# Two feed-forward layers with seven-product matmuls: when a gate's partial copies may overwrite their buffers, and how the hidden chunks are cut into parts

## The edit

Each copy of a gate waits for the block that reads the buffer it overwrites, not for all blocks of the step. The parts go from 2, 3, 3, 3 steps to 3, 3, 3, 2 (6, 6, 6, 4 chunks), and an out unit group comes one step later. The second and third low blocks are made at the same point, the fourth one item earlier. In the second pass, the differences that the next pass's norm blocks need are taken after the updates of chunks 3, 5 and 7 instead of after each odd one. The logarithms of the recurrence's decay move from ahead of the layer loop to step 4 of the first pass of each layer. The loads of past forgets move from after the first pass to behind the load of its last "up" unit, with a wait for an out unit.

```diff
-PART_STEPS = ((0, 1), (2, 3, 4), (5, 6, 7), (8, 9, 10))
+PART_STEPS = ((0, 1, 2), (3, 4, 5), (6, 7, 8), (9, 10))
+LAST = 9
+SUMS_BEHIND = {3: (0,), 5: (1,), 7: (2, 3)}
...
-        if s in (2, 5, 8):
-            units += [("out", s // 3, v) for v in range(4)]
+        if s in (3, 6, 9):
+            units += [("out", s // 3 - 1, v) for v in range(4)]
...
                     if kind == "up":
                         load(S[name], n, L, 0, (w1, 0, KD, s * 256 + FFN, 256))
+                        if name == "ffn1" and s == STEPS - 1:
+                            past_forgets(L)
...
             def past_forgets(L):
-                st, k = S["ffn1"], 2 * len(FFN_UNITS) - 1
+                st, k = S["ffn1"], 2 * FFN_UNITS.index(("out", 2, 3))
                 wait_apart(sp, filled[st.slot(k)], st.turn(k, L) + 1)
...
-                past_forgets(L)
                 pr = S["pair"]
...
-            def buffers_free(st, f, n, L):
+            def buffers_free(st, f, n, m, L):
                 kind, s, v = FFN_UNITS[n]
-                if kind == "out" and v == 0:
+                if kind == "out" and v == 0 and m == 0:
                     act.wait_ge(mov_ready, blocks_ready(L, f, PART_STEPS[s][-1], 4))
-                elif kind == "gate" and FFN_UNITS[n - 1][0] == "out":
+                elif kind == "gate" and m == 1 and FFN_UNITS[n - 1][0] == "out":
                     act.wait_ge(freed[st.slot(2 * n - 2)], st.turn(2 * n - 2, L) + 1)
-                elif kind == "gate" and 0 < s <= 8:
-                    act.wait_ge(mov_ready, blocks_ready(L, f, s - 1, 4))
-                elif kind == "gate" and s > 8:
-                    act.wait_ge(a_ready, L * 12 + (6 * f + 2 * (s - 8)))
+                elif kind == "gate" and m < 2 and 0 < s <= LAST:
+                    act.wait_ge(mov_ready, blocks_ready(L, f, s - 1, (1, 3)[m]))
+                elif kind == "gate" and m < 2 and s > LAST:
+                    act.wait_ge(a_ready, L * 8 + (4 * f + 2 * (s - LAST - 1) + m + 1))
...
-                if m == 0:
-                    buffers_free(st, f, n, L)
+                buffers_free(st, f, n, m, L)
...
                 elif m == 1:
                     moving_lo(f, s - 1, 2, M_T2, M_T3 + 1, two(tmp[2][:, 0:N]), L)
+                    moving_lo(f, s - 1, 3, M_B21, M_B22 + 1, two(tmp[5][:, 0:N]), L)
                 elif m == 2:
-                    moving_lo(f, s - 1, 3, M_B21, M_B22 + 1, two(tmp[5][:, 0:N]), L)
-                else:
                     moving_lo(f, s - 1, 4, M_T4, M_T4 + 1, tmp[3][:, 0:HF].rearrange("p (a n) -> p a n", a=1), L)
...
                             even_hidden(f, s, L)
+                            if f == 0 and s == 4:
+                                dve.drain()
+                                decays()
...
                                 norm_next(L, c, 24, L + 1, 0)
-                                norm_sums(L, L * 16 + 16, c, L + 1, 0)
+                                for kk in SUMS_BEHIND.get(c, ()):
+                                    norm_sums(L, L * 16 + 16, 2 * kk, L + 1, 0)
+                                    norm_sums(L, L * 16 + 16, 2 * kk + 1, L + 1, 0)
...
+            def decays():
+                dve.wait_ge(consts_ready, 2)
+                log1p(spt[1][:], spt[2][:], spt[3][:], spt[4][:], spt[2][:])
+                dve.tensor_scalar(spt[3][:], lam, -1.0, 0.0, ALU.mult, ALU.max)
+                dve.drain()
+                dve.tensor_tensor(spt[4][:], spt[3][:], spt[2][:], ALU.add)
+                dve.drain()
+                dve.tensor_scalar(decay[:, :, 0, :], spt[4][:], -8.0, None, ALU.mult)
+                dve.tensor_scalar(decay[:, :, 1, :], spt[4][:], 8.0, None, ALU.mult)
```

More of the change, by code:

```diff
@@ L135, in ffn_items @@
     for n, (kind, s, v) in enumerate(FFN_UNITS):
-        if kind == "up" and s in (3, 6, 9):
+        if kind == "up" and s in (2, 5, 8):
             at += 1
@@ L249, in build @@
             with ExitStack() as m2:
-                ah = sb("ah", [P, 6, N], F32R, m2)
-                al = sb("al", [P, 6, N], F32R, m2)
+                ah = sb("ah", [P, 4, N], F32R, m2)
+                al = sb("al", [P, 4, N], F32R, m2)
             with ExitStack() as m2:
@@ L431, in raw_ready @@
         def raw_ready(L, f, s, nth):
-            return L * 48 + (24 * f + 3 * s + nth)
+            return L * 54 + (27 * f + 3 * s + nth)
         def blocks_ready(L, f, s, nth):
-            return L * 64 + (32 * f + 4 * s + nth)
+            return L * 72 + (36 * f + 4 * s + nth)
         def copied(L, f, n, nth):
@@ L689, in ffn @@
                                 if kind == "last" and v == 0 and j == 0:
-                                    pe.wait_ge(a_ready, L * 12 + (6 * f + c + 1))
+                                    pe.wait_ge(a_ready, L * 8 + (4 * f + c + 1))
                                 for t, (weights, moving) in enumerate(((wh, mov_h), (wh, mov_l), (wl, mov_h))):
@@ L1078, in ffn @@
                         elif kind == "gate" and m == 6:
-                            if s < 8:
-                                moving_first(f, s, s - PART_STEPS[(s + 1) // 3][0], L)
+                            if s < LAST:
+                                moving_first(f, s, s % 3, L)
                             act.wait_ge(gate_in, L * 44 + (22 * f + 2 * s + 2))
                             act.activation(tmp[5][:, 0:N], tmp[5][:, 0:N], ACT.Silu).then_inc(silu_ready, 1)
-                        elif kind == "up" and m == 0 and 0 < s <= 8:
-                            moving_second(f, s - 1, s - 1 - PART_STEPS[s // 3][0], L)
+                        elif kind == "up" and m == 0 and 0 < s <= LAST:
+                            moving_second(f, s - 1, (s - 1) % 3, L)
                         elif kind == "last" and m % 2:
@@ L1093, in ffn @@
                                 norm_next(L, c, 24, L + 1, 0)
-                                if c % 2:
-                                    norm_sums(L * 16 + 16, c // 2)
+                                for kk in SUMS_BEHIND.get(c, ()):
+                                    norm_sums(L * 16 + 16, kk)
                         i += 1
@@ L1400, in moving_lo @@
             def moving_lo(f, s, nth, a, b, raw, L):
-                kk = s - PART_STEPS[(s + 1) // 3][0]
+                kk = s % 3
                 dve.wait_ge(mov_hi, blocks_ready(L, f, s, nth))
@@ L1421, in even_hidden @@
                 else:
-                    kept_whole(2 * (s - 8), kept[:, 0:2, :])
+                    kept_whole(2 * (s - LAST), kept[:, 0:2, :])
             def odd_hidden(f, s, L):
@@ L1428, in odd_hidden @@
                 dve.tensor_tensor(pf[:, 0:N], pf[:, 0:N], tmp[1][:, 0:N], ALU.mult)
-                if s >= 8:
-                    kept_whole(2 * (s - 8) + 1, two(pf[:, 0:N]))
+                if s >= LAST:
+                    kept_whole(2 * (s - LAST) + 1, two(pf[:, 0:N]))
                     return
@@ L1452, in up_blocks @@
                     odd_hidden(f, s - 1, L)
-                elif s > 8:
+                elif s > LAST:
                     return
@@ L1600, in _ @@
             dve.scalar_tensor_tensor(out=spt[0][:], in0=lam, scalar=-1.0, in1=lam, op0=ALU.mult, op1=ALU.max).then_inc(pre_done, 1)
[L1601 to L1608, removed]
             with dve.Fori(0, DEPTH) as L:
@@ L1613, in _ @@
                 dve.tensor_copy(bf[:], bfor[:, bass.ds(L, 1)])
-                dve.tensor_copy(dk[:, :, :].rearrange("p a t -> p (a t)"), decay[:, bass.ds(L, 1), :, :].rearrange("p l a t -> p (l a t)"))
                 dve.wait_ge(wf_hi, L + 1)
@@ L1621, in _ @@
                 ffn("ffn1", 0, L)
+                dve.tensor_copy(dk[:, :, :].rearrange("p a t -> p (a t)"), decay[:, bass.ds(L, 1), :, :].rearrange("p l a t -> p (l a t)"))
                 fv = S["fv"]
```

## The program it belongs to

```python
D_MODEL, FFN_HIDDEN, DEPTH = 1024, 2816, 2

def rms_norm(x, g):
    xf = x.astype(jnp.float32)
    y = xf * lax.rsqrt(jnp.mean(xf * xf, axis=-1, keepdims=True) + RMS_EPS)
    return (y * g.astype(jnp.float32)).astype(x.dtype)

def swiglu(x, w_in, w_out):
    gate, up = jnp.split(x @ w_in, 2, axis=-1)
    return (jax.nn.silu(gate) * up) @ w_out

def hybrid_layer(x, p, attn_fn, lru_h0, lru_buf, sc_buf):
    x = x + 0.5 * swiglu(rms_norm(x, p['ffn1_norm']), p['ffn1_w_in'], p['ffn1_w_out'])
    h = rms_norm(x, p['mix_norm'])
    q, k, v, f, bx_in, by_in, sb, sc, sx, g = split_columns(h @ p['w_in'])
    logf = jax.nn.log_sigmoid((f + p['b_forget']).astype(jnp.float32))
    o_a = attn_fn(q, k, v, logf)          # the sample tokens also read past forgets from pages
    ...
    log_a = -LRU_C * r * jax.nn.softplus(-lam.astype(jnp.float32))   # inside rg_lru
    ...
    x = x + merged @ p['w_out']
    x = x + 0.5 * swiglu(rms_norm(x, p['ffn2_norm']), p['ffn2_w_in'], p['ffn2_w_out'])
    return x, (k, v, logf, h_last, lru_buf_new, sc_buf_new)
```

## Baseline

| | before |
|---|---|
| median of three runs | 3035.36 us (3030.13 to 3038.66) |
| the profiled execution | 3030.68 us |
| its span | 3028.6 us |
| TensorE matmul busy | 2827.6 us (93%), 20752 matmuls, 0.136 us each |
| VectorE busy | 2168.4 us (72%) |
| ScalarE busy | 1331.2 us (44%) |
| GpSimd busy | 579.7 us (19%) |
| DMA, mean over the span | 83 GB/s |
| granted TensorE clock, mean | 0.977 |

### One profiled run, no edit

How to read it: one execution, slowest core, us unless ns; L and a number is a source line. 1 busy time by engine, 2 the same in 40 slices (tenths; PEclk the granted TensorE clock), 3 DMA queues, 4 the chain that set the end, 5 groups by cost and what they waited for, 6 DMA issues and landing times.

```text
span 3028.6 us, 59749 instructions
## 1 busy us (share of the span) xinstructions
PE 2827.6 (93%) x20752; PEld 2742.9 (91%) x20752; DVE 2168.4 (72%) x3317; ACT 1331.2 (44%) x2393; POOL 579.7 (19%) x472
## 2 busy tenths in 40 slices
PE   4989999999999998989988989999999999989997
PEld 4888999898999998989988989999889999989897
DVE  5878776766655588778778778767766447878777
ACT  4444444455532344434444444435555223444444
POOL 2323321000000123323123323210000002323231
PEclk8999999999999999999999999999999999999999
DMA  2222222333222222222212222233332223122222
GB/s 87 84 77 77 73 89 79 103 95 88 83 83 83 85 77 78 76 79 84 85 64 77 77 78 84 85 91 87 88 94 80 83 83 98 57 84 85 74 91 77
DMA packets 299402, 250.31 MB, mean 83 GB/s; under 512 B 20899, under 2 KB 296563, under 8 KB 299175
## 3 DMA queue, kind: packets, MB, share of 16 engines
q1 hardware_dynamic: 297031, 242.44, 26.2%
q0 software_dynamic: 2144, 4.98, 0.5%
HBM read 240.04 MB, written 7.34 MB: 82 GB/s over the span
## 4 chain that ended last, share of the span: by engine, by line
PE 60%; DVE 17%; DVEq 8%; issue 7%; ACT 5%; SPq 1%; POOLq 1%; ACTq 0%; DMA 0%
PE ps L608 30%; PE ps L656 16%; PE ps L693 9%; DVE wlo L1394 5%; ACT whi L1021 2%; DVEq L1499 2%; DVE x L1498 2%; DVEq L1503 1%; DVE kept L1417 1%; DVE bl L1404 1%; DVEq L1432 1%; DVEq L1415 1%; DVE kept L1420 1%; PE ps L821 1%; DVE tmp L1445 1%
## 5 line engine op out<-in xcount | busy, mean ns | idle before, releaser
L1394 DVE TENSOR_TENSOR wlo<-wraw,whi 128x512 fp32r<-128x512 f32 (+2 forms) x500 | 382.1, 766 | 224.5 <-ACT whi L1021 218.6
L1325 DVE TENSOR_TENSOR wlo<-wraw,whi 128x1024 fp32r<-128x1024 f32 (+1 forms) x188 | 221.2, 1177 | 317.9 <-ACT whi L985 317.1
L1939 POOL TENSOR_TENSOR wsum<-wraw 128x512 f32<-128x512 f32 (+2 forms) x184 | 229.8, 1249 | 1049.6 <-DVE wlo L1394 683.3
L985 ACT ACTIVATE whi<-wraw 128x1024 fp32r<-128x1024 f32 (+1 forms) x188 | 191.6, 1020 | 393.6 <-PE ps L608 379.3
L608 PE MATMUL ps<-hh,whi 128*128 128x288 f32 x1664 | 362.1, 299 | 0.0
L608 PE MATMUL ps<-hl,whi 128*128 128x288 f32 x1664 | 357.7, 297 | 0.0
L608 PE MATMUL ps<-hh,wlo 128*128 128x288 f32 x1664 | 357.5, 296 | 0.0
L1021 ACT ACTIVATE whi<-wraw 128x512 fp32r<-128x512 f32 (+2 forms) x500 | 283.5, 571 | 119.8 <-PE ps L656 75.2
L1394 DVE TENSOR_TENSOR wlo<-wsum,whi 128x512 fp32r<-128x512 f32 (+2 forms) x368 | 270.5, 746 | 62.1 <-ACT whi L1021 61.3
L693 PE MATMUL ps<-hh,whi 128*128 128x288 f32 x1408 | 304.2, 298 | 8.9 <-DVE hl L1588 4.7
L693 PE MATMUL ps<-hl,whi 128*128 128x288 f32 x1408 | 303.7, 298 | 0.0
(11 more groups left out here) (363 smaller groups left out, 6757.3 us busy)
## 6 DMA issues: line engine op xcount, KB each, us to landing
wraw<-in_ffn_w_in SPq DMA_DIRECT2D x88, 1024.0 KB
wraw<-in_ffn_w_out SPq DMA_DIRECT2D x48, 768.0 KB
wraw<-in_w_in SPq DMA_DIRECT2D x28, 1024.0 KB
wraw<-in_w_in SPq DMA_DIRECT2D x56, 512.0 KB
wraw<-in_w_branch SPq DMA_DIRECT2D x24, 512.0 KB
wraw<-in_w_out SPq DMA_DIRECT2D x9, 1024.0 KB
wraw<-in_ffn_w_out SPq DMA_DIRECT2D x16, 512.0 KB
kv<-in_cache_k SPq DMA_DIRECT2D x128, 64.0 KB, 1.9
```

The costliest lines, as they stand in the source:

```text
L985: act.activation(split_tile(into, j, rowwise), raw_tile(slot, j, rowwise), ACT.Copy).then_inc(hi_ready, 1)
L1325: dve.tensor_tensor(split_tile(lo, j, rowwise), raw_tile(slot, j, rowwise), split_tile(hi, j, rowwise).bitcast(F32), ALU.subtract).then_in ...
L1394: ins = dve.tensor_tensor(ring(wlo, i), weights_of(st, i), ring(whi, i).bitcast(F32), ALU.subtract)
L1939: pool.tensor_tensor(out, x0, x1, op).then_inc(wsum_ready, 1)
```

## Expected

TensorE was taken as the bound in the feed-forward passes, busy 2827.6 of 3028.6 us. The terms -49 - 6 - 4 + 4 - 2 + 5 gave -52 us, so 2983 us, range 2958 to 3010.

## On the chip

Run time went down by 2.3%.

| | before | after |
|---|---|---|
| median | 3035.64 us (3030.13 to 3038.66, 4 runs) | 2964.17 us (2962.73 to 2966.0, 4 runs) |
| ratio | | 0.9767, 95% interval 0.975 to 0.9784 |
| the profiled execution | 3030.68 us | 2966.0 us |
| its span | 3028.6 us | 2963.9 us |
| TensorE matmuls | 20752, busy 2827.6 us | 20704, busy 2799.9 us |

A forecast was written before the change was run, and what follows sets the result against it.

The forecast's parts named there:

- about 1 us of each stop comes back as a wait for a weight split: Feed-forward gates: VectorE runs behind TensorE, so about 1 us of each stop returns as a wait for "wlo".
- 53 us won: Feed-forward gates: copies into "kept" go earlier, winning 53 us of TensorE's 80.1 us wait in 32 stops.
- The 4 us taken off for step 8: Feed-forward passes: step 8 now builds blocks and gets such stops too, 4 us lost.
- the rest of the change as 3 us won: Terms beside the copies: matmuls -6, logarithms -4 and +4, forget loads -2, end of layer 0 +5 us.
- 6 us of matmuls: Output passes: two chunks move to the seven-product form, dropping 48 matmuls in all, 6 us won.
- a loss of 5 us at the end of layer 0 alone: End of layer 0: four chunks leave too little matmul time over VectorE's updates and norm sums, 5 us lost.
- The forget loads and the logarithms were forecast to win 2 us together: Loads delay a gate's weights: 5 us lost, 2 won; logarithms: 4 us won at the start, 4 lost in gates.

## Looking back

### Why the prediction was right, and where it was wrong

The forecast was 2983 us, range 2958 to 3010; measured were 2964.17 us. The range held, but two groups of terms were off, in opposite ways, and that they nearly cancelled was luck.

**The main cause is the condition of the gates' copies.** The prediction said that ScalarE held TensorE up because the first copy of a gate (the seven-product unit of a step) waited until VectorE had made all blocks of the step before, though it overwrites none of what the last block reads. That is shown: the waits' condition changed alone takes the kernel from 3034.31 to 2948.52 us, and all 32 stops behind that copy are gone. Making VectorE's low blocks earlier, with the waits as they were, takes it from 3032.16 to 2983.38 us, because the stops get shorter and the output blocks' first copy goes earlier; both together give 2939.41 us. The two gains overlap, 86 and 49 us alone, 93 us together.

**That about 1 us of each stop comes back as a wait for a weight split was right.** Waits for `wlo`, VectorE's low parts of the weights, rose from 47.1 us in 40 stops to 76.1 us in 71 with the new waits and the new order and nothing else, 0.9 us for each new stop.

**The step "53 us won" from the earlier copies was mis-sized: the new waits and the new order together won 93 us.** (The 4 us taken off for step 8 belong to the new parts, below.) Two terms were missing. The output blocks (the units that take a part through the output matrix) have stops of their own, which were left out; they lost 50.0 us before and 38.3 us with waits and order, 12 us. And many a stop cost more than its length, because the granted clock was at 0.50 behind it. In the step-6 gate of the first pass of the kernel before TensorE stopped 3.17 us, and its matmuls then came 0.24 us apart instead of 0.13 (matmuls of before in order of time, then windows in which they ran, with the busy time of each engine and the granted clock as the third number from the end):

```profile
299.61 0.61 PE L656 MATMUL ps<-th,whi 128*128 128x288 f32 x1 [3.17 <-ACT kept L1062]
300.02 0.44 PE L656 MATMUL ps<-tl,whi 128*128 128x288 f32 x1
300.26 0.44 PE L656 MATMUL ps<-th,wlo 128*128 128x288 f32 x1
300.50 0.44 PE L656 MATMUL ps<-th,whi 128*128 128x288 f32 x1
```

```profile
293.10:296.40 3.30, 3.30 (x25) 3.10 (x24) 3.00 (x4) 1.66 (x4) 1.67 (x1) 1.00 0.00 0
299.60:305.50 5.90, 5.89 (x24) 5.89 (x25) 2.08 (x3) 2.22 (x5) 0.00 (x0) 0.50 0.00 0
305.80:310.40 4.60, 4.60 (x37) 4.60 (x37) 3.09 (x6) 2.27 (x5) 0.28 (x1) 1.00 0.73 232
```

In the middle window the clock was at 0.50, the lower of its two levels, and 24 matmuls took 5.9 us. In the kernel before such a stretch followed 21 of the 32 stops, all 21 of them 2.0 us or longer; with waits and order alone the gates have 31 stops over 0.3 us, the longest 1.8 us, and 2 of them were followed by one. Before, 340 matmuls of the gates ran in such stretches and lost 35.2 us over 0.133 us each; with waits and order alone 71 did, and lost 7.5 us. That is 28 us. With these two terms taken off, 93 - 12 - 28 = 53 us are left, as forecast: the price of the stops themselves was right (in the traces those of the gates over 0.3 us fall from 88 to 34 us). The Trainium skill ("TensorE: Matmul & The Clock Gate", What's actually happening) names two states of this clock, 1.2 and 2.4 GHz; the trace agrees, 0.50 and 1.00 in the windows above. The same gate with waits and order alone stops 1.17 us at most and stays at 1.00:

```profile
281.30:302.00 20.70, 19.53 (x145) 19.11 (x145) 18.10 (x25) 9.49 (x19) 6.24 (x4) 1.00 0.27 89
```

**The step that counted the rest of the change as 3 us won was wrong: it loses 25 us**, 2939.41 to 2964.17 us. Point by point:

- Parts of 6, 6, 6, 4 chunks: 6 us of matmuls were forecast and counted, 6.4. The four-chunk output blocks, which lost 24.3 us before for lack of work to cover their copies and splits, were not thought of; 14 us are won there. The shorter last part was taken as a loss of 5 us at the end of layer 0 alone; the last parts of all four passes lost 27 us, since TensorE outruns the last step's hidden values and the norm sums (in one of them it waits 2.42 us for hidden values, with the old parts 1.09 us, and 4.21 us for a weight split behind the sums, with the old parts not at all). About 9 of the 27 us are slower matmuls, as 99 of the last parts' matmuls now run at a granted clock of 0.50, where 14 did. The gate behind step 8, which now builds blocks, does lose 5.2 us over the four passes, where 4 were forecast; but the gate of step 2, which no longer follows a four-chunk output block, loses 6 us less. In all the new parts cost 5 us (2946.59 to 2951.39).
- The norm sums behind the updates were not given a term of their own. They cost 7 us (2939.41 to 2946.59): the wait for the next pass's first gate grew from 3.5 to 10.3 us and the program's end by 4 us, for 2 us won in the last parts.
- The forget loads and the logarithms were forecast to win 2 us together, and cost 13 us (2951.39 to 2964.17). That the page loads would delay a gate's weights was right, but the traces show 14 us lost for 9 won, where 5 lost for 7 saved were forecast. The 16 loads hold the load queue for 18.24 us ahead of these weights. The logarithms cost 7 us in the gates, where 4 were forecast, and win about 1 at the start, where 4 were: the first gate waits for a weight split 19.7 us instead of 20.5.

With the 4 us for step 8 on its side, the rest was forecast to lose 1 us and lost 25. So 40 us more of gain stand against 24 us more of loss, and only that brought the sum near.

### What to carry to other kernels

When one engine's copy waits for "all done" of another, ask for each buffer which instruction reads it last, and wait for that one; here this alone was worth 86 of 3034 us. A change that bundles such a fix with moves of work onto the engine that is already late should be timed piece by piece, since here the new waits and order without the rest were 25 us faster than the whole. Work put off on that engine (sums, logarithms) or set ahead of a large load in a queue (16 page loads) came back here at the next wait; look first whether that place has slack in the trace.

### What the runs showed of the hardware that was not expected

A stop of TensorE can cost about as much again behind it. With 3.17 us of standstill the granted clock fell to 0.50, and the next 24 matmuls took 5.9 us instead of the 3.2 us that 24 take at 0.133 us each, 2.7 us more. It does not follow every stop: behind another one, of 3.19 us, that ended at 180.98 us the clock stayed at 1.00, and 45 matmuls ran in the next 6 us:

```profile
181.00:187.00 6.00, 6.00 (x45) 6.00 (x46) 3.18 (x5) 3.75 (x8) 0.00 (x0) 1.00 0.17 46
```

VectorE's subtractions take longer beside GpSimd's weight sums. In the whole change all 36 splits of two blocks that began during a GpSimd sum took 1.57 to 1.86 us and ended 0.61 to 0.62 us behind that sum; the 72 others took 0.75 us. Here the first of two begins ahead of the sum and takes 0.75 us, the second begins during it and takes 1.85 us:

```profile
318.67 2.52 DVE L1406 TENSOR_TENSOR bl<-tmp,bh 128x576 fp32r<-128x576 f32 x2
...
318.90 1.67 POOL L1947 TENSOR_TENSOR wsum<-wraw 128x512 f32<-128x512 f32 x1 [7.45 <-DVE wlo L1396]
```

That is 1.1 us more at the very place where VectorE is late. The Trainium skill ("SBUF — State Buffer", Who interferes with whom) says that a VectorE instruction with two inputs in SBUF contends with a GpSimd instruction that reads SBUF, and that the order of issue decides which of the two is held up; the trace agrees, as the split that began first kept its 0.75 us and the one that began during the sum ended 0.62 us behind it. No run here moved the GpSimd sums to test it.
